# Delta rule's values convolved by token from shifted copies out of HBM, in place of transposing on TensorE

## The chip, the cores and the metric

One Trainium2 chip; the program runs on one of its cores. The metric is the device time of one execution in microseconds (us). The kernel before takes 2355.34 us, the median of 3 runs from 2354.68 to 2355.84. A difference of 0.2% is 4.7 us.

## The reference, cut to what matters

Two layers follow one another on an input of 256 tokens by 2048 features, all in float32. The first is a hybrid layer: a norm, one wide matmul with `w_in`, an mLSTM branch, a gated delta rule branch, a matmul with `w_out` and two gates. The second is an attention and gated-linear-attention layer with a feed-forward part. The change touches the delta rule branch and the last norm of the second layer. The branch first convolves its queries, keys and values along the tokens with four taps for each feature, then takes a silu:

```
def _causal_conv_silu(x, w):                 # x: (1, 256, 3*2048), w: (4, 3*2048)
    xp = jnp.pad(x, ((0, 0), (kw - 1, 0), (0, 0)))
    y = sum(w[j] * xp[:, j:j + s] for j in range(kw))
    return jax.nn.silu(y)
...
qkv = _causal_conv_silu(dn_qkv, dn_conv_w)
dq, dk_, dv_ = jnp.split(qkv, 3, axis=-1)    # 16 heads of 128 each
dq, dk_ = _l2norm(heads(dq)), _l2norm(heads(dk_))
beta = sigmoid(dn_b); g = -exp(dn_a_log) * softplus(dn_a + dn_dt_bias)
h_b = _gated_delta_chunkwise(dq, dk_, heads(dv_), beta, g)
# solves (I + A) [W_v, W_k] = [beta v, ...] with A from k k^T, strictly lower triangular
...
out = _rmsnorm(x, final_norm_w_2)            # end of the second layer
```

Silu of a sum needs each feature's own four taps and the three tokens before. With tokens on partitions a shift by a token crosses partitions; with features on partitions it is a shift along the free dimension.

## The kernel before, in words

The work is a list of 780 half-steps ("halves", `HALVES`), each a 128 by 512 weight pair of rows against the 256 tokens. A half is 12 matmuls on TensorE (PE) of 128x512, three for each product (`product`, lines 1352 to 1354), as weights and activations are each split in a rounded high part and a low rest. ScalarE (ACT) makes the high half of a weight piece (`split` in its program, the 128x1024 copy at line 1380), VectorE (DVE) the low half (`split` in its program, the 128x1024 subtraction at line 1779), and the matmuls of half n wait for the low half of n. The split of half n+3 stands in slot n of both engines' programs (`AHEAD` is 3), behind all other steps of that slot, and its high half waits until the matmuls of half n-1 are done. SyncE (SP) loads the weight pieces, one DMA of 1 MB for two halves, and waits for the splits that free one of three buffers.

All other work is put by `side_table` into the slots between the halves. Each engine runs through the slots in order: in a slot first the side steps that stand there, in the order in which they were put, then (PE) the half's product or (ACT, DVE) the splits. Nothing is reordered, so a step that waits holds up every later split on its engine. PE does its side steps ahead of the product of the same slot. `settle` gives the side steps their homes: 15 blocks of 128x1024 in one arena and four PSUM banks, each handed to the next user with a wait for the last reader.

The delta rule works in four groups of four heads (g = 0 to 3). For each, the jobs `dk`, `dq`, `dv`, `dz` of 8 halves each make keys, queries, values and gate, and `kept` moves each result, tokens on partitions, into the arena. `kept_conv` then puts, for each of `dk`, `dq` and `dv`: `convturn`, 8 transposes on PE (line 944) that bring features onto partitions in PSUM; `convtap`, four ACT copies scaled by the last tap and 12 DVE operations of 128x253 to 128x255 that add the other three; `convsilu`, a tanh on ACT and a 128x1024 operation on DVE. Four DVE-POOL steps matter below; slots are counted from s, the slot behind the first after `dz` ends:

- `dss` (slot s+1): DVE sums up squares, GpSimd (POOL) takes a power, DVE finishes four small operations and goes on to the split. DVE waits for POOL in the middle.
- `dsc` (s+8 to s+10): PE's scores, multiplied by decays on DVE.
- `nout`, `nin`, `dinv` (from s+11): blocks go through HBM to POOL, which inverts small triangles in 63 operations one after another; `tout` on SP (s+24, or s+29 in groups 1 and 3) and `tin` on ACT (s+27 or s+33) bring the inverse back. SP and ACT wait in place.
- `dv` (s+36, or five later in groups 1 and 3): 8 transposes on PE turn the convolved values back to tokens on partitions, and two DVE operations scale them by beta out of PSUM into the block `bv`, which the solve reads.

In groups 0 and 2 the mLSTM scores `mscore` share the slots behind `tin`. In groups 1 and 3, `msq`, `mgated` and `mout` of an mLSTM pair stand at s+29 to s+31: POOL takes a power for `msq` behind `dinv`, DVE then scales (`mgated`), and PE transposes (`mout`). Last of all comes `tail`: for each 128 tokens a sum, a square, a mean, POOL's power, the scaling, and four stores of 128x512 issued by SP.

Of the kernel before, what the change touches and what calls it, by code (L numbers as in the profile page):

```python
# [219 lines left out]
def side_table():  # L220
# [20 lines left out]

    for key in ("dk0",):
        kept_conv(key, END[key])
# [116 lines left out]
def gla_at(put, hp, s, k, v, t):  # L360
# [19 lines left out]
    "conv": ("convturn", "convtap", "convsilu"),  # L380
# [20 lines left out]
for _engine, _names in {  # L401
        "pe": "cols0 cols xturn gate1 fsum rel1 convturn dnorm dsc dX dv du0 dbu du1 do dout chan mdec mscore "
              "mturn mnum mout ggate2 gsum gscore gkend gstate go gout alog aturn apv fturn",
        "act": "xturn sqsum kept tanh convtap convsilu dnorm du0 du1 donorm dout chan mexp mturn msq mout "
               "ggabs ggexp ggln gkend gsq gout aexp aturn apv fturn",
        "dve": "cols xturn kept silu gate0 gate2 fsum rel0 rel1 convtap convsilu dsc dT dX dv dbu do "
               "dgate mdec mm mden mgate mgated yb yhalf ya yres x1w gload ggate0 ggate2 ggate3 gscore ggated anorm res2 res4 fact "
               "fturn fweight",
        "pool": "nscale dss drhs dmask donorm dgate mrhs msq gsq anorm tail"}.items():
    for _name in _names.split():  # L410
        SIGNALS[_engine][_name] = ("",)
# [23 lines left out]
def block_table():  # L435
# [10 lines left out]
    for job in JOBS:  # L446
        key, kind = job[0], kind_of(job[0])
        if kind in KEPT:
            n = number_of(key) if key not in ("gq", "gk") else 0
            last = {"dk": ("pe:convturn", key, 2), "dq": ("pe:convturn", key, 2), "dv": ("pe:convturn", key, 2),  # L450
                    "mv": ("pe:mnum", n), "gv": ("pe:go", n), "av": ("pe:apv", n, 3)}
            live(("raw", key), ("kept", key), last.get(kind, ("pe:chan", key, 2)))
        if kind in ("dk", "dq", "dv"):
            live(("y", key), ("convtap", key, 0), ("pe:dv", n, 1) if kind == "dv" else ("pe:dsc", n, 5))
            live(("th", key), ("convsilu", key), ("dve:convsilu", key))
# [11 lines left out]
    for g in range(4):  # L467
# [10 lines left out]
        live(("bv", g), ("dv", g, 0), ("pe:du1", g))  # L478
# [43 lines left out]
def bank_table():  # L522
# [3 lines left out]
            "dX": "dve", "dv": "dve", "du0": "act", "dbu": "dve", "du1": "act", "do": "dve", "dout": "act",  # L526
# [47 lines left out]
def settle(table, homes):  # L574
# [8 lines left out]
    for row in sorted(table, key=lambda r: place(r[1])):  # L583
# [3 lines left out]
        if row[3] is not None:  # L587
# [19 lines left out]
def _build(nc, ctx, a, out):  # L607
# [29 lines left out]
    t_dram = nc.dram_tensor("delta_inverses", (4, 2 * HB * NSUB, SUB, SUB), F32, kind="Internal").ap()  # L637
    line_dram = nc.dram_tensor("rel_line", (AT_H, 2 * T), F32, kind="Internal").ap()
# [33 lines left out]
    DMAS = {"dma:rel0": 32, "dma:rel1": 16, "dma:gload": 96, "dma:const2": 16,  # L672
            "dma:cout": 16, "dma:cin": 16, "dma:nout": 128, "dma:nin": 64, "dma:unit": 16, "dma:tout": 64, "dma:tin": 64}

    def blk(*name):
        h = BLOCK_HOME[name]
        return arena[:, 2 * KD * T + h * BLK:2 * KD * T + (h + 1) * BLK]
# [27 lines left out]
    def heads(ap, i):  # L705
        return by_head(part(ap, i))

# [141 lines left out]
    def sync_program(e):  # L849
# [81 lines left out]
        for i in range(NT):  # L931
            for n, scaled in ((0, "act:tail:b0"), (3, "dve:tail:b3"), (2, "dve:tail"), (1, "act:tail")):
# [6 lines left out]
    def tensor_program(e):  # L939
# [151 lines left out]
        def dv(g, i):  # L1091
            w.wait_ge(*at("dve:convsilu", f"dv{g}"))
            p, y = open_bank("dv", g, i), blk("y", f"dv{g}")
            for h in range(HB):
                m = turn(p[:, h * P:(h + 1) * P], y[:, h * T + i * P:h * T + (i + 1) * P])
            m.then_inc(sem("pe:dv"))

        def apply_U(g, i, p):
            U, bv = heads(blk("U", g), i), heads(blk("bv", g), i)
# [4 lines left out]
        def du0(g):  # L1104
            w.wait_ge(*at("dve:dY", g, P))
            w.wait_ge(*at("dve:dv", g, 0))
# [216 lines left out]
        def product(idx, tiles=tuple(range(NT))):  # L1323
# [33 lines left out]
            elif idx == NH - 1:  # L1357
# [3 lines left out]
                     ddecay=ddecay, dsc=dsc, dX=dX, dY=dY, dv=dv, du0=du0, dbu=dbu, du1=du1,  # L1361
# [14 lines left out]
    def scalar_program(e):  # L1376
# [20 lines left out]
        def small_inputs(n):  # L1397
# [11 lines left out]
            if n == 6:  # L1409
                for lo, r, name in ((0, 8, "ml_i_bias"), (8, 8, "ml_f_bias"), (16, 16, "dn_a_log"),  # L1410
# [74 lines left out]

        def convsilu(key):
            th = claim("th", key)
            w.wait_ge(*at("dve:convtap", key, 2))
# [54 lines left out]
        def dout(g, i):  # L1543
            w.wait_ge(*at("dve:cols"))
            w.wait_ge(*at("pe:dout", g, i))
            copy(acts[:, KD + g * HB:KD + (g + 1) * HB, i * P:(i + 1) * P], by_head(bank("dout", g, i)),
# [42 lines left out]
        def mout(pr, c):  # L1589
            w.wait_ge(*at("dve:cols"))  # L1590
            w.wait_ge(*at("pe:mout", pr, c))
            p = bank("mout", pr, c)
# [132 lines left out]
        def tail(i):  # L1725
# [5 lines left out]
            for n in range(2):  # L1731
                copy(part(blk("x2", n), i), part(blk("x2", n), i), scale=r[:, i:i + 1]).then_inc(sem("act:tail"))

# [15 lines left out]
        def split_rows(idx):  # L1749
# [3 lines left out]
            if l >= LRING:  # L1753
# [4 lines left out]
                     rel1=rel1, convtap=convtap, convsilu=convsilu, dnorm=dnorm, ddecay=ddecay,  # L1758
# [16 lines left out]
    def vector_program(e):  # L1775
# [83 lines left out]
        def gate1():  # L1859
            p, r = bank("gate1"), scale_of("x")[0]  # L1860
            w.wait_ge(*at("pe:gate1"))
            w.wait_ge(*at("dve:nscale", "x"))
            w.wait_ge(sem("dma:gate_bias"), 64)
# [64 lines left out]

        def convsilu(key):
# [62 lines left out]
        def dv(g, i):  # L1992
            bv, hb = claim("bv", g), stat(NT * HB, "hb", g)
            w.wait_ge(*at("pe:dv", g, i))
            tt(heads(bv, i), by_head(bank("dv", g, i)), over(hb[:, i * HB:(i + 1) * HB], 2, P), ALU.mult
               ).then_inc(sem("dve:dv"))

        def dbu(g):
            b = part(blk("bv", g), 1)
            w.wait_ge(*at("dve:dv", g, 1))  # L2000
# [274 lines left out]
        def tail(i):  # L2275
            b, (r, hr), total = blk("x2", 3), scale_of("r4"), stat(NT, "total", "r4")
            if i == 0:
                w.wait_ge(*at("pe:xturn", "u3", 7))
# [6 lines left out]
            after(e.tensor_reduce(total[:, i:i + 1], acc("r4")[:, i, :], AX, ALU.add))  # L2285
            ts(total[:, i:i + 1], total[:, i:i + 1], 1.0 / D, ALU.mult, EPS, ALU.add).then_inc(sem("dve:tail"))
# [17 lines left out]
        def split_rows(idx):  # L2304
# [6 lines left out]
                     gate2=gate2, fsum=fsum, rel0=rel0, rel1=rel1, convtap=convtap, convsilu=convsilu, dss=dss,  # L2311
# [174 lines left out]
```

## Time and profile before

| | us |
|---|---|
| median of 3 runs | 2355.34 |
| the profiled execution | 2355.34 |
| its span | 2353.5 |
| PE busy | 2342.0 (100%) |
| DVE busy | 1430.4 (61%) |
| ACT busy | 1180.2 (50%) |
| POOL busy | 260.2 (11%) |
| DMA, mean | 183 GB/s |

The span runs from the first to the last instruction of the profiled execution; 1.84 us of its time lie around the span. Busy times are unions of an engine's instructions. A PE that is busy all the time is one that always has a matmul in flight, so a gain has to shorten PE's own list, and a loss has to make PE wait.

### The profile page before, as it was taken

The page shows a single profiled execution, that of the slowest core. Times are in us where ns is not written, and L with a number is a line of the kernel's source. Part 1 is how long each engine was busy: PE and PEld are TensorE (multiplying, and loading weights), DVE is VectorE, ACT ScalarE, POOL GpSimd, SP SyncE. Part 2 cuts the span into 40 slices and gives each one's busy share as a digit, 9 for nine tenths or more (in the row PEclk, how much of TensorE's full clock was granted, in tenths as well). Part 3 has the DMA queues.
Part 4 walks back from the last instruction along what each step waited for, and adds up shares of the span by engine and source line. Part 5 has one row for each costly group of instructions (what it writes and reads, how often), then busy time and mean ns, then how long its engine had stood idle before and what let it go on. Part 6 is the DMA issues. An engine that isn't in the chain of part 4 may idle for free.

```text
span 2353.5 us, 28332 instructions
## 1 busy us (share of the span) xinstructions
PE 2342.0 (100%) x11368; PEld 1928.9 (82%) x11368; DVE 1430.4 (61%) x1708; ACT 1180.2 (50%) x1688; POOL 260.2 (11%) x344
## 2 busy tenths in 40 slices
PE   9999999999999999999999999999999999999998
PEld 7888888888888888888888778788888888888887
DVE  6655665675566555665865556576555455457775
ACT  6544454554445444555645455565444444445664
POOL 0063005306300530000000010000000000000000
PEclk9999999999999999999999999999999999999999
DMA  6565457546545754765675554466656655655554
GB/s 218 192 182 170 145 185 185 174 144 178 169 147 182 184 180 161 233 201 193 214 238 162 164 170 144 143 212 217 195 181 191 192 188 184 193 195 190 191 192 143
DMA packets 241425, 430.80 MB, mean 183 GB/s; under 512 B 32276, under 2 KB 36637, under 8 KB 241294
## 3 DMA queue, kind: packets, MB, share of 16 engines
q1 hardware_dynamic: 228240, 413.45, 54.9%
q10 hardware_dynamic: 13054, 15.54, 2.2%
q8 instruction: 90, 1.47, 0.2%
q14 instruction: 41, 0.34, 0.0%
HBM read 423.66 MB, written 5.29 MB: 182 GB/s over the span
## 4 chain that ended last, share of the span: by engine, by line
PE 99%; ACT 0%; issue 0%; DVE 0%; ACTq 0%; POOLq 0%; POOL 0%; DVEq 0%
PE gemm L1352 30%; PE gemm L1354 30%; PE gemm L1353 30%; PE side L944 3%; PE side L1042 1%; PE side L1275 0%; PE side L1290 0%; PE side L1314 0%; PE side L1101 0%; PE side L1046 0%; PE side L1244 0%; PE side L1158 0%; PE side L1149 0%; PE side L1087 0%; PE side L1067 0%
## 5 line engine op out<-in xcount | busy, mean ns | idle before, releaser
L1779 DVE TENSOR_TENSOR weight_lo<-weight_raw,weight_hi 128x1024 fp32r<-128x1024 f32 x776 | 963.5, 1245 | 732.8 <-ACT weight_hi L1380 730.6
L1380 ACT ACTIVATE weight_hi<-weight_raw 128x1024 fp32r<-128x1024 f32 x780 | 821.4, 1056 | 846.9 <-PE gemm L1354 819.7
L1352 PE MATMUL gemm<-weight_hi,x_hi 128*128 128x512 f32 x2368 | 937.7, 396 | 0.0
L1354 PE MATMUL gemm<-weight_hi,x_lo 128*128 128x512 f32 x2368 | 922.8, 390 | 0.0
L1353 PE MATMUL gemm<-weight_lo,x_hi 128*128 128x512 f32 x2368 | 922.0, 389 | 0.0
L1352 PEld LDWEIGHTS gemm<-weight_hi,x_hi 128*128 128x128 f32 x2368 | 444.7, 188 | 97.2 <-issue 7.9
L1354 PEld LDWEIGHTS gemm<-weight_hi,x_lo 128*128 128x128 f32 x2368 | 444.4, 188 | 94.2
L1353 PEld LDWEIGHTS gemm<-weight_lo,x_hi 128*128 128x128 f32 x2368 | 445.0, 188 | 88.8 <-issue 0.5
L1352 PE MATMUL gemm<-weight_hi,lhs_hi 128*128 128x512 f32 x736 | 287.1, 390 | 0.0
L1354 PE MATMUL gemm<-weight_hi,lhs_lo 128*128 128x512 f32 x736 | 286.4, 389 | 0.0
L1353 PE MATMUL gemm<-weight_lo,lhs_hi 128*128 128x512 f32 x736 | 286.3, 389 | 0.0
L2331 POOL TENSOR_TENSOR stats<-stats,minus_half 128x4 f32<-128x4 f32 (+4 forms) x20 | 28.1, 1407 | 1843.4 <-DVE stats L1782 1843.4
L1354 PEld LDWEIGHTS gemm<-weight_hi,lhs_lo 128*128 128x128 f32 x736 | 138.1, 188 | 28.9
L1352 PEld LDWEIGHTS gemm<-weight_hi,lhs_hi 128*128 128x128 f32 x736 | 138.2, 188 | 28.4
L1353 PEld LDWEIGHTS gemm<-weight_lo,lhs_hi 128*128 128x128 f32 x736 | 138.2, 188 | 28.4
L2331 POOL TENSOR_TENSOR arena<-arena 128x28 f32<-128x28 f32 (+26 forms) x256 | 136.6, 533 | 63.3 <-DMA arena<-delta_blocks 43.6
L1779 DVE TENSOR_TENSOR lhs_lo<-arena,lhs_hi 128x512 fp32r<-128x512 f32 x184 | 126.0, 685 | 0.5 <-ACT lhs_hi L1380 0.5
L1380 ACT ACTIVATE lhs_hi<-arena 128x512 fp32r<-128x512 f32 x184 | 113.3, 616 | 1.1 <-PE gemm L1354 1.1
L1380 ACT ACTIVATE arena<-side 128x512 f32<-128x512 f32 (+1 forms) x77 | 41.3, 575 | 114.1 <-PE side L944 76.8
L944 PEld LDWEIGHTS side<-constants,arena 128*128 128x128 f32 (+3 forms) x646 | 74.8, 141 | 15.6 <-issue 5.1
L944 PE MATMUL side<-constants,arena 128*128 128x128 f32 (+3 forms) x646 | 86.1, 274 | 1.1 <-DVE x_lo L1785 1.0
L1453 ACT ACTIVATE arena<-gemm,stats 128x512 f32<-128x512 f32 x66 | 41.8, 686 | 46.6 <-PE gemm L1354 46.6
(200 smaller groups left out, 1017.4 us busy)
## 6 DMA issues: line engine op xcount, KB each, us to landing
weight_raw<-in_w_in_dram SPq DMA_DIRECT2D x206, 1024.0 KB, 5.1
weight_raw<-in_w_out_dram SPq DMA_DIRECT2D x48, 1024.0 KB, 5.1
weight_raw<-in_w_gate_dram SPq DMA_DIRECT2D x44, 1024.0 KB, 5.2
weight_raw<-in_w_up_dram SPq DMA_DIRECT2D x44, 1024.0 KB, 5.2
weight_raw<-in_w_down_dram SPq DMA_DIRECT2D x44, 1024.0 KB, 5.0
arena<-rel_line ACTq DMA_DIRECT2D x8, 384.0 KB, 6.3
weight_raw<-in_w_in_dram SPq DMA_DIRECT2D x4, 512.0 KB, 6.8
arena<-delta_blocks ACTq DMA_DIRECT2D x16, 128.0 KB, 5.3
```

The source lines that it names most:

```text
L944: return e.transpose(o, i, IDN[0:n, 0:n])
L1042: m = e.matmul(p[:, (h % 2) * T:(h % 2 + 1) * T], yk[:, h * T:h * T + P], y[:, h * T:(h + 1) * T], start=True, stop=True)
L1352: e.matmul(pair[i][:, :], xh[:, s], wh, start=first, stop=False)
L1353: e.matmul(pair[i][:, :], xh[:, s], wl, start=False, stop=False)
L1354: m = e.matmul(pair[i][:, :], xl[:, s], wh, start=False, stop=last)
L1380: return e.activation(o, i, ACT.Copy, scale=scale)
L1453: s = e.activation(part(b, i), pair_of(key)[i][:, :], ACT.Tanh, scale=hr[:, i:i + 1])
L1779: return e.tensor_tensor(o, x, y, op)
L2331: return e.tensor_tensor(o, x, y, op)
```

## The change

It convolves the values with tokens left on partitions. `token_conv` takes the place of `kept_conv` for the `dv` jobs, so `convturn` and `convtap` of `dv` and the transposes of the step `dv` go. For each group ACT issues six DMAs: `vout` writes the kept values to HBM behind three rows of zeros, three `vshift` read them back one, two and three tokens later, and two `vrows` load the four tap rows for the group's 512 features, spread over all partitions. DVE does `vtap` 0 (one 128x1024 multiplication) and `vtap` 1 to 3 (a 128x1024 multiplication and a 128x1024 addition each, the second waiting for the first). `convsilu` of `dv` moves from behind the values to slot s+21. The step `dv` is one 128x1024 DVE multiplication in place, and `bv` goes. The shifted values and tap rows lie in the part of the arena that the last `mout` and `dout` fill later, which therefore wait for the last group's taps; the zero rows are written once near the start. In `tail`, ACT issues two of the four stores, and three of the four partial sums are reduced ahead of time, so that a reduction and a scaling become one small operation.

```
+    def token_conv(g, slot):
+        s = END[f"dz{g}"] + 1
+        put(slot, "kept", f"dv{g}")
+        put(slot + 1, "vout", g)
+        put(s - 5, "vrows", g, 1)
+        put(s - 3, "vshift", g, 1)
+        put(s - 2, "vtap", g, 0)
+        put(s - 0, "vtap", g, 1)
+        put(s + 10, "vrows", g, 0)
+        put(s + 12, "vshift", g, 2)
+        put(s + 15, "vtap", g, 2)
+        put(s + 16, "vshift", g, 3)
+        put(s + 19, "vtap", g, 3)
+        put(s + 21, "convsilu", f"dv{g}")
...
-        for key in (f"dk{g}", f"dq{g}", f"dv{g}"):
+        for key in (f"dk{g}", f"dq{g}"):
             if key != "dk0":
                 kept_conv(key, END[key])
+        token_conv(g, END[f"dv{g}"])
         put(END[f"dz{g}"], "tanh", f"dz{g}")
...
-        put(s + 36, "dv", g, 0), put(s + 36, "dv", g, 1)
+        put(s + 36, "dv", g)
...
-        def dv(g, i):                                  # PE
-            w.wait_ge(*at("dve:convsilu", f"dv{g}"))
-            p, y = open_bank("dv", g, i), blk("y", f"dv{g}")
-            for h in range(HB):
-                m = turn(p[:, h * P:(h + 1) * P], y[:, h * T + i * P:h * T + (i + 1) * P])
-            m.then_inc(sem("pe:dv"))
...
+        def vtap(g, z):                                # DVE
+            y = claim("y", f"dv{g}") if z == 0 else blk("y", f"dv{g}")
+            if z == 0:
+                w.wait_ge(*at("dma:vrows1", g))
...
+                tt(by_tile(y), by_tile(blk("raw", f"dv{g}")), over(tap_row(g, 0), 1, NT), ALU.mult).then_inc(sem("dve:vtap"))
+            else:
+                S = by_tile(blk("shifted", g, z))
+                w.wait_ge(*at("dve:vtap", g, z - 1))
+                w.wait_ge(*at(f"dma:vrows{1 if z == 1 else 0}", g))
+                w.wait_ge(*at(f"dma:vshift{z}", g))
+                after(tt(S, S, over(tap_row(g, z), 1, NT), ALU.mult))
+                tt(y, y, blk("shifted", g, z), ALU.add).then_inc(sem("dve:vtap"))
...
-        def dv(g, i):                                  # DVE
-            bv, hb = claim("bv", g), stat(NT * HB, "hb", g)
-            w.wait_ge(*at("pe:dv", g, i))
-            tt(heads(bv, i), by_head(bank("dv", g, i)), over(hb[:, i * HB:(i + 1) * HB], 2, P), ALU.mult
-               ).then_inc(sem("dve:dv"))
+        def dv(g):
+            y, hb = units(blk("y", f"dv{g}")), stat(NT * HB, "hb", g)
+            w.wait_ge(*at("dve:convsilu", f"dv{g}"))
+            w.wait_ge(*at("dve:dss:ck", g))
+            tt(y, y, over(hb, 2, P), ALU.mult).then_inc(sem("dve:dv"))
...
+        def vout(g):                                   # ACT
+            w.wait_ge(*at("act:kept", f"dv{g}"))
+            w.wait_ge(*at("dve:kept", f"dv{g}"))
+            load(s_dram[g, CONV - 1:CONV - 1 + T, :].rearrange("(t p) n -> p t n", p=P),
+                 by_tile(blk("raw", f"dv{g}")), "dma:vout")
+        def vshift(g, j):
+            w.wait_ge(*at("dma:vout", g))
+            w.wait_ge(sem("dma:zero_rows"), 16)
+            load(by_tile(claim("shifted", g, j)),
+                 s_dram[g, CONV - 1 - j:CONV - 1 - j + T, :].rearrange("(t p) n -> p t n", p=P), f"dma:vshift{j}")
...
-            after(e.tensor_reduce(total[:, i:i + 1], acc("r4")[:, i, :], AX, ALU.add))
-            ts(total[:, i:i + 1], total[:, i:i + 1], 1.0 / D, ALU.mult, EPS, ALU.add).then_inc(sem("dve:tail"))
+            stt(total[:, i:i + 1], acc("r4")[:, i, 3:4], 1.0 / D, rest[:, i:i + 1], ALU.mult, ALU.add).then_inc(sem("dve:tail"))
```

## Rows read from the trace of the kernel before

**Rows 1.** The page: PE's busy time, and the chain by engine.
```profile
PE 2342.0 (100%) x11368; PEld 1928.9 (82%) x11368; DVE 1430.4 (61%) x1708; ACT 1180.2 (50%) x1688; POOL 260.2 (11%) x344
...
PE 99%; ACT 0%; issue 0%; DVE 0%; ACTq 0%; POOLq 0%; POOL 0%; DVEq 0%
```

**Rows 2.** The chain, group 0's `convturn` and `dv` transposes: start us, us, what.
```profile
93.24 0.87 PE side L944 x8
...
234.09 1.02 PE side L944 x8
```

**Rows 3.** Timeline around `dss`, groups 0 and 3, DVE, POOL, PE: start us, us, instruction.
```profile
117.88 1.22 DVE L1779 TENSOR_TENSOR weight_lo<-weight_raw,weight_hi 128x1024 fp32r<-128x1024 f32 x1
119.02 0.17 DVE L1782 TENSOR_SCALAR stats<-stats 128x16 f32<-128x16 f32 x1
...
125.12 1.21 DVE L1779 TENSOR_TENSOR weight_lo<-weight_raw,weight_hi 128x1024 fp32r<-128x1024 f32 x1
...
119.26 2.91 POOL L2331 TENSOR_TENSOR stats<-stats,minus_half 128x16 f32<-128x16 f32 x1 [85.00 <-DVE stats L1782]
...
126.41 0.39 PE L1354 MATMUL gemm<-weight_hi,x_lo 128*128 128x512 f32 x1
126.63 0.39 PE L1352 MATMUL gemm<-weight_hi,x_hi 128*128 128x512 f32 x1
...
769.57 1.21 DVE L1779 TENSOR_TENSOR weight_lo<-weight_raw,weight_hi 128x1024 fp32r<-128x1024 f32 x1
...
771.16 0.39 PE L1352 MATMUL gemm<-weight_hi,x_hi 128*128 128x512 f32 x1
```

**Rows 4.** Groups by line and shape: DVE, both inputs in SBUF: busy us, mean ns.
```profile
L1779 DVE TENSOR_TENSOR arena<-arena 128x1024 f32<-128x1024 f32 x7 | 8.5, 1218 | 0.0
```

**Rows 5.** Timeline of `dinv` on POOL, groups 0 and 1, single operations beside DVE.
```profile
162.68 35.80 POOL L2331 TENSOR_TENSOR arena<-arena 128x1024 f32<-128x1024 f32 x63 [9.82 <-DMA arena<-delta_blocks]
...
395.76 38.83 POOL L2331 TENSOR_TENSOR arena<-arena 128x1024 f32<-128x1024 f32 x63 [12.15 <-DMA arena<-delta_blocks]
...
421.36 0.68 DVE L1785 SCALAR_TENSOR_TENSOR arena<-arena,gemm 128x512 f32<-128x512 f32 x1
421.50 0.32 POOL L2331 TENSOR_TENSOR arena<-arena 128x60 f32<-128x60 f32 x1
...
428.79 0.28 POOL L2331 TENSOR_TENSOR arena<-arena 128x49 f32<-128x49 f32 x1
...
429.28 1.23 DVE L1779 TENSOR_TENSOR weight_lo<-weight_raw,weight_hi 128x1024 fp32r<-128x1024 f32 x1 [1.43 <-ACT weight_hi L1380]
429.50 1.14 POOL L2331 TENSOR_TENSOR arena<-arena 128x42 f32<-128x42 f32 x1
```

**Rows 6.** Timeline behind `dinv`, group 0: `tout`, `tin`, low half, product of half 65.
```profile
199.25 2.62 SPq L900 DMA_DIRECT2D delta_inverses<-arena  x4
...
203.26 1.83 ACTq L1536 DMA_DIRECT2D arena<-delta_inverses  x4
...
207.40 1.23 DVE L1779 TENSOR_TENSOR weight_lo<-weight_raw,weight_hi 128x1024 fp32r<-128x1024 f32 x1 [7.15 <-ACT weight_hi L1380]
...
209.29 0.48 PE L1352 MATMUL gemm<-weight_hi,x_hi 128*128 128x512 f32 x1
```

**Rows 7.** Timeline behind `dinv`, group 1: `msq` on POOL, `mgated`, `mout`.
```profile
435.72 1.01 POOL L2331 TENSOR_TENSOR stats<-stats,minus_half 128x4 f32<-128x4 f32 x1 [0.41 <-DVE stats L1782]
...
438.51 1.65 DVE L1785 SCALAR_TENSOR_TENSOR arena<-side,stats,arena 128x256 f32<-128x256 f32 x4
...
441.52 1.03 PE L944 MATMUL side<-constants,arena 128*128 128x128 f32 x8
```

**Rows 8.** DMA issues by line: KB each, median us from issue to landing.
```profile
arena<-x ACTq DMA_DIRECT2D x4, 512.0 KB, 4.1
```

**Rows 9.** The last stores' issues on SP: duration ns min/median/max.
```profile
L934 SPq DMA_DIRECT2D out_dram<-arena x8: 332/437/457, 2344.4 to 2349.7; - x8
```

**Rows 10.** Stretches: us, busy times, granted clock, DMA share, GB/s.
```profile
2349.20:2353.50 4.30, 0.00 (x0) 0.00 (x0) 0.00 (x0) 0.00 (x0) 0.00 (x0) 0.50 0.74 244
```

More of the change, by code:

```diff
@@ L379 @@
     "scalars": ("gate0", "gate1", "gate2", "fsum", "rel0", "rel1"),
-    "conv": ("convturn", "convtap", "convsilu"),
+    "conv": ("convturn", "convtap", "convsilu"), "vconv": ("vrows", "vout", "vshift", "vtap"),
     "delta": ("dnorm", "dss", "drhs", "ddecay", "dmask", "dsc", "dinv", "dT", "dX", "dY", "dv", "du0",
@@ L405 @@
                "ggabs ggexp ggln gkend gsq gout aexp aturn apv fturn",
-        "dve": "cols xturn kept silu gate0 gate2 fsum rel0 rel1 convtap convsilu dsc dT dX dv dbu do "
+        "dve": "cols xturn kept silu gate0 gate2 fsum rel0 rel1 vtap convtap convsilu dsc dT dX dv dbu do "
                "dgate mdec mm mden mgate mgated yb yhalf ya yres x1w gload ggate0 ggate2 ggate3 gscore ggated anorm res2 res4 fact "
@@ L449, in block_table @@
             n = number_of(key) if key not in ("gq", "gk") else 0
-            last = {"dk": ("pe:convturn", key, 2), "dq": ("pe:convturn", key, 2), "dv": ("pe:convturn", key, 2),
+            last = {"dk": ("pe:convturn", key, 2), "dq": ("pe:convturn", key, 2),
                     "mv": ("pe:mnum", n), "gv": ("pe:go", n), "av": ("pe:apv", n, 3)}
-            live(("raw", key), ("kept", key), last.get(kind, ("pe:chan", key, 2)))
+            if kind == "dv":
+                live(("raw", key), ("kept", key), ("dve:vtap", n, 0), ("dma:vout", n))
+                live(("y", key), ("vtap", n, 0), ("pe:du1", n))
+                for z in range(1, CONV):
+                    live(("shifted", n, z), ("vshift", n, z), ("dve:vtap", n, z), home=NBLK + 7)
+                for z in range(2):
+                    live(("taps", n, z), ("vrows", n, z), ("dve:vtap", n, 1 if z else 3), home=NBLK + 3)
+            else:
+                live(("raw", key), ("kept", key), last.get(kind, ("pe:chan", key, 2)))
+        if kind in ("dk", "dq"):
+            live(("y", key), ("convtap", key, 0), ("pe:dsc", n, 5))
         if kind in ("dk", "dq", "dv"):
-            live(("y", key), ("convtap", key, 0), ("pe:dv", n, 1) if kind == "dv" else ("pe:dsc", n, 5))
             live(("th", key), ("convsilu", key), ("dve:convsilu", key))
@@ L586, in settle @@
         free = [h for h in range(homes) if h not in kept and (h not in now or done(now[h]) < start)]
-        if row[3] is not None:
+        if row[3] is not None and row[3] >= homes:
+            h = row[3]
+            assert h not in now or done(now[h]) < start, ("taken", row[0], now[h])
+        elif row[3] is not None:
             assert row[3] in free, ("taken", row[0], now[row[3]])
@@ L706, in heads, with tap_row @@
         return by_head(part(ap, i))
+    def tap_row(g, j):
+        r = CONV - 1 - j
+        return part(blk("taps", g, r // 2), r % 2)
     def by_tile(ap):
@@ L931, in sync_program @@
         for i in range(NT):
-            for n, scaled in ((0, "act:tail:b0"), (3, "dve:tail:b3"), (2, "dve:tail"), (1, "act:tail")):
+            for n, scaled in ((3, "dve:tail:b3"), (2, "dve:tail")):
                 w.wait_ge(*at(scaled, i))
@@ L1409, in small_inputs @@
             if n == 6:
+                load(s_dram[:, 0:CONV - 1, :].rearrange("g r n -> r g n"), over(xfer[0:CONV - 1, 0:NC], 1, 4), "dma:zero_rows")
                 for lo, r, name in ((0, 8, "ml_i_bias"), (8, 8, "ml_f_bias"), (16, 16, "dn_a_log"),
@@ L1591, in mout @@
             w.wait_ge(*at("pe:mout", pr, c))
+            if pr == 3:
+                w.wait_ge(*at("dve:vtap", 3, CONV - 1))
             p = bank("mout", pr, c)
@@ L1732, in tail @@
                 copy(part(blk("x2", n), i), part(blk("x2", n), i), scale=r[:, i:i + 1]).then_inc(sem("act:tail"))
+            for n, scaled in ((0, "act:tail:b0"), (1, "act:tail")):
+                w.wait_ge(*at(scaled, i))
+                load(out[0, i * P:(i + 1) * P, n * NC:(n + 1) * NC], part(blk("x2", n), i), "dma:store")
         def split(idx):
@@ L1862, in gate1 @@
             w.wait_ge(*at("dve:nscale", "x"))
+            w.wait_ge(sem("dma:zero_rows"), 16)
             w.wait_ge(sem("dma:gate_bias"), 64)
```

43 lines of the change are left out of this document (30 added, 13 removed).

## The prediction

> **What bounds the kernel now.** I read the page's busy times first: PE is busy for the whole span, and the chain of waits that ended last is PE in 99 of 100 parts [rows 1]. So there are two kinds of change that move the end: work taken off PE's own list, and an input that now comes too late for PE. All else is free. The chain's rows by line give the first kind: the work on PE that goes. For the second kind I looked in the timelines of DVE and POOL for the halves whose low part ends just ahead of their matmuls. Most low parts are several us early. There are two families of tight places, and the change puts DVE work ahead of both of them: the half behind `dss`, where DVE waits for POOL [rows 3], and the places behind `dinv`, where DVE or PE waits for POOL's long list [rows 6, 7].
>
> **What goes: 8.2 us.** The `convturn` of a value job is 0.87 us of PE, and the transposes of the step `dv` are 1.02 us [rows 2]. Both stand on the chain as PE work that nothing overlaps, once in each group: 4 x 1.89 = 7.56 us. In the tail SP issues four stores one behind another for each 128 tokens, 437 ns each in the middle [rows 9]; with ACT beside it the last store is issued at least one position earlier, 0.44 us. The separate scaling that becomes part of another operation is one small DVE operation fewer on the tail's chain, 0.17 us by the nearest row [rows 3]. Together 0.6 us, between 0 (the last transfer's landing is unchanged) and 1.3 (two positions and two operations). The sum is 8.2 us.
>
> **What comes ahead of `dss`: 8.1 us.** Take group 0, where s = 35. `vtap` 1 stands in slot s, behind the low part of half 37 and ahead of `silu`, the low part of 38 and `dss`. It is a multiplication and an addition of 128x1024 with both inputs in SBUF; such an operation takes 1218 ns [rows 4], and the next DVE operation starts 1.14 us after the start of the one before (117.88 to 119.02 [rows 3]). The addition waits for the multiplication. So the step takes about 1.22 + 1.14 = 2.4 us. From there on DVE has no idle time that could take it in, but for the 2.9 us in which it waits for POOL, and that wait moves along: DVE's squares, POOL's power of 2.91 us, four small DVE operations and the low part of half 39, which starts at 125.12 and ends at 126.33. PE's first matmul that needs it starts at 126.63, so the slack is 0.30 us. The stall is 2.4 - 0.3 = 2.1 us. In group 3 the same two instants are 770.78 and 771.16, a slack of 0.38 and a stall of 2.0 us; groups 1 and 2 show the same slack as group 3. Sum: 2.1 + 3 x 2.0 = 8.1 us. The other bound is 0, if the step found idle time; the upper one is 2 x 1.22 with no overlap, 4 x 2.1 = 8.4 us.
>
> **What comes beside `dinv`: 14.0 us.** POOL's 63 operations follow one another without a gap, and what they take depends on DVE. A POOL operation takes 0.28 us alone, 0.32 beside a DVE operation that reads PSUM, and 1.14 beside a low part, whose two inputs lie in SBUF: 0.86 us more [rows 5]. The new DVE operations read SBUF alone. In slots s+15 to s+21 they are five: two each of `vtap` 2 and 3, and `convsilu` of the values, which ran ahead of this stretch before. I count 0.86 us for each. Bounds: 0, as beside the PSUM row, and 1.22 us, if POOL stands still for the whole of a DVE operation.
>
> In even groups POOL's end has a slack of its own. `tout` on SP, then `tin` on ACT bring the inverse back, ACT stands in `tin` meanwhile, and its high part behind `tin` releases the low part that starts at 207.40 after 7.15 us of idle [rows 6]. Half 65 starts on PE at 209.29, the low part ends at 208.63: 0.66 us. A `dinv` that grows also keeps one more low part inside it: DVE's last operation ahead of this idle time began at about 200.25 - 1.22 = 199.03, beside the end of `dinv` at 198.48, so one slot's low part more falls in. Six operations make 6 x 0.86 = 5.2 us, less 0.66: 4.5 us, twice 9.0.
>
> In odd groups `dinv` is followed by POOL's `msq` after 0.41 us of idle time, by `mgated` on DVE and by `mout` on PE: `mgated` ends at 438.51 + 1.65 = 440.16, and PE starts `mout` at 441.52, 1.36 us later [rows 7]. Five operations make 4.3 us, less 0.41 and 1.36: 2.5 us, twice 5.0. With the bounds for one operation, the sum over all groups goes from 0 to 2 x (6 x 1.22 - 0.66) + 2 x (5 x 1.22 - 1.77) = 22.0 us. I take 0.86, as it was measured for this pair of engines on operands that both lie in SBUF.
>
> The Trainium skill, page "SBUF — State Buffer", section "Who interferes with whom", says that a VectorE instruction with two SBUF inputs contends with GpSimd reading SBUF, and that the one issued second waits for the first to end. By that rule a POOL operation would wait out up to all of a 1.22 us DVE operation. It would give the upper bound above; the rows agree on which operands collide, and give 0.86.
>
> **What costs nothing, and its cover.** Matmuls follow one another 0.22 us apart (126.41 and 126.63 [rows 3]), so a half takes 12 x 0.22 = 2.6 us. The split in slot n is for half n+3 and may start when half n-1 is done: a low part has three halves, 7.9 us, for two operations of at most 1.23 us [rows 5], which leaves 5.4 us of slack where no step waits. `vtap` 0 takes 1.22 us of that two slots before `vtap` 1, and `vtap` 2 and 3 take 2.4 us each; they price through POOL alone. `convsilu` in slot s+21 moves one operation within such slack. The step `dv` becomes one operation of about 1.22 us in place of two that read PSUM; the solve waits for the inverse, which is later. ACT issues six DMAs more per group, and `zero_rows` once; each takes ACT about 0.44 us, as on SP [rows 9], out of the same 5.4 us. A 512 KB load on ACT's queue lands 4.1 us after its issue [rows 8]; `vshift` 1 is issued three slots, some 8 us, ahead of `vtap` 1, and `vshift` 2 and 3 three slots ahead of theirs, so that no tap waits. `vshift` 3 reuses a place and waits on ACT for DVE's `vtap` 2, one slot earlier in order; what queues behind it, a high part, has a slot to spare. If a landing took twice as long, a tap would wait for about 0.1 us and no more. `vshift` 2 stands on ACT's queue just ahead of the `nin` that feeds POOL: 0 if the rings share their bandwidth, 4.1 us per group if `nin` is served behind it; I take 0, as some 12 MB come in addition to a stream of 183 GB/s over 2.3 ms (430 MB). SP's own queue is not passed by the moved step; its `tout` only waits for POOL longer, with the weight loads queued behind it, which are a buffer of two halves, some 5 us, ahead.
>
> **Sum.** 8.1 + 9.0 + 5.0 - 8.2 = +13.9 us. The profiled execution's span of 2353.5 becomes 2367.4, and with the 1.84 us around it 2369.2 us; that execution stands at the median of the runs shown, so nothing is corrected.
>
> **Rivals.**
> *The taps are covered (faster).* The mechanism is DVE's idle time: 2.65 us of it stand ahead of the low part of half 37, a place that one slot more would give `vtap` 1, and each tap in `dinv` may fall where POOL is between operations. It decides if `vtap` 1 delays the low part of 39 by under 0.30 us and POOL loses under 0.13 us for each new operation (0.66 / 5). Then the gain of 8.2 stays: 2347.1 us. For it speaks DVE's share of 61% [rows 1]; against it the order inside slot s and the unbroken list of POOL.
> *POOL is not slowed.* The new operations cost POOL nothing that arrives, and only the stall behind `dss` is left: 8.1 - 8.2 = -0.1, so 2355.2 us. For it speaks that five collisions could fall in part on the slack; against it 1.14 beside 0.28 us [rows 5].
> *PE's clock falls in the new waits.* The granted clock of the last stretch is 0.50, the lower of the two levels (1.2 GHz), some 4 us after PE's last matmul [rows 10], and the stalls behind `tin` are of that length. A half at the lower level takes 5.4 instead of 2.7 us, so one or two slow halves at two or more of these places add 6 to 11 us: 2375 to 2380 us. Against it: the shorter stalls are 2 us long. The Trainium skill, page "TensorE: Matmul & The Clock Gate", section "HAM oscillation — how this bites in real kernels", describes matmul streams that lose their full clock in gaps; no stretch within the work shows it here.
> *The shifted load delays `nin`.* POOL starts later by 1 to 4.1 us in each group, which adds to every stall: 4 x 2 = 8 us in the middle, 2377 us.
>
> **How the numbers follow.** The forecast gets 0.60, the taps covered 0.12, POOL not slowed 0.12, the clock 0.08 and the late `nin` 0.08. The likeliest's own range is 2363 to 2376 us, from 0.5 to 1.1 us for a collision and one collision more or fewer in each group. The range that should hold the time 8 times in 10 reaches down to the second rival and up to the last, 2354 to 2378 us; it leaves out the first rival and part of the clock's. What a measurement of this kernel can't tell from no change is 0.2%, 4.7 us, thus 2350.6 to 2360.1: faster 0.12 (the first rival), same 0.12 (the second), slower 0.76 (the others).
>
> **What would show it.** PE's waits ahead of the products of halves 39, 111, 167 and 239, about 2 us each, with DVE named as releaser; about 4.5 us ahead of 65 and 193; about 2.5 us ahead of the `mout` that follows `dinv` in groups 1 and 3; `dinv` itself about 40 to 41 us long in group 0 for 35.8, and 43 in group 1 for 38.8. POOL's operations beside `vtap` should show 1.1 us and more. If `dinv` keeps its length, the third step is wrong; if half 39 doesn't wait, the second; if `nin` lands later, the last rival holds; a granted clock below 1 in a wait speaks for the third.

## The result and the profile after

The changed kernel takes 2375.86 us, the median of 4 runs (2373.86 to 2376.81), for 2355.41 us before (4 runs, 2354.68 to 2355.84): 1.0086 times as long, 95% interval 1.0073 to 1.0099. That is 20.5 us slower; the forecast was 13.9 us slower. The profiled execution is the shortest of the four, 2373.86 us with a span of 2372.0, which is 18.5 us more than the span before.

First the page of the changed kernel: busy times, and the chain that ended last by engine.

```profile
PE 2341.7 (99%) x11304; PEld 1925.2 (81%) x11304; DVE 1455.1 (61%) x1684; ACT 1174.4 (50%) x1672; POOL 280.0 (12%) x344
...
PE 82%; POOL 7%; issue 5%; DVE 2%; DMA 1%; ACT 1%; SPq 1%; ACTq 0%; POOLq 0%; DVEq 0%
```

Against [rows 1] the share of PE in the chain has gone from 99 to 82 of 100 parts, and POOL, which was not in it, has 7. POOL is busy 20 us longer with the same 344 instructions. What PE waited for is in the view of waits of the same kernel (engine and line, who ended the wait: us in total, times, longest):

```profile
PE gemm L1379 <- DVE weight_lo L1834: 16.9, 7, 4.7
PE side L978 <- DVE arena L1840: 2.7, 2, 1.4
```

The view of waits of the kernel before has no low part of a weight among PE's waits. Where they stand is told by the start of each half's first matmul in the two traces: the difference between after and before grows or shrinks in steps. All steps above 0.3 us, added up by cause, for the changed kernel's profile and for that of a second execution (`r1_changed_again`, below):

| cause, halves | forecast, us | after, us | again, us |
|---|---|---|---|
| matmuls that are gone (27, 71, 99, 148, 155, 199, 227, 276) | -7.6 | -6.96 | -6.92 |
| low part behind `dss` late (39, 111, 167, 239) | +8.1 | +8.45 | +8.42 |
| low part behind `tin` late (65, 193) | +9.0 | +9.36 | +10.76 |
| `mout` behind `dinv` late (138, 266) | +5.0 | +3.17 | +4.29 |
| slow matmuls behind a wait | not in the sum | +4.94 | +5.97 |
| the rest, the end among it | -0.6 | -0.5 | -0.3 |
| span | +13.9 | +18.5 | +22.2 |

**Behind `dss`.** DVE in the changed kernel, from the low part of half 37 to that of 39, and PE's first matmul of half 39 (start us, us, instruction, idle before and its releaser):

```profile
114.43 1.23 DVE L1834 TENSOR_TENSOR weight_lo<-weight_raw,weight_hi 128x1024 fp32r<-128x1024 f32 x1 [2.59 <-ACT weight_hi L1407]
115.57 2.48 DVE L1834 TENSOR_TENSOR arena<-arena 128x1024 f32<-128x1024 f32 x2
117.96 1.28 DVE L1840 SCALAR_TENSOR_TENSOR arena<-arena,gemm 128x512 f32<-128x512 f32 x2
119.16 1.22 DVE L1834 TENSOR_TENSOR weight_lo<-weight_raw,weight_hi 128x1024 fp32r<-128x1024 f32 x1
...
123.49 1.08 DVE L1837 TENSOR_SCALAR stats<-stats 128x8 f32<-128x8 f32 x2 [2.95 <-POOL stats L2404]
...
126.40 4.33 DVE L1834 TENSOR_TENSOR weight_lo<-weight_raw,weight_hi 128x1024 fp32r<-128x1024 f32 x3
...
127.67 0.50 PE L1379 MATMUL gemm<-weight_hi,x_hi 128*128 128x512 f32 x1 [1.93 <-DVE weight_lo L1834]
```

The second row is `vtap` 1, the idle time that could have taken it in stands one row above it, and behind it nothing is idle but the wait for POOL, as long as in [rows 3].

**Beside POOL's inverse.** The inverse of group 0, and one POOL operation beside one of `vtap` 2, in the changed kernel:

```profile
164.24 40.97 POOL L2404 TENSOR_TENSOR arena<-arena 128x1024 f32<-128x1024 f32 x63 [10.19 <-DMA arena<-delta_blocks]
...
176.92 1.31 DVE L1834 TENSOR_TENSOR arena<-arena 128x1024 f32<-128x1024 f32 x1
...
177.23 1.13 POOL L2404 TENSOR_TENSOR arena<-arena 128x48 f32<-128x48 f32 x1
```

40.97 for 35.80 us in [rows 5]: 5.2 us, as six operations of 0.86 us make. In group 1 it is 43.36 us for 38.83, 4.5 us, for five operations and 4.3 us forecast. The POOL operation ends 0.13 us behind DVE's (178.36 and 178.23). What follows in group 0, as in [rows 6]:

```profile
205.96 2.63 SPq L934 DMA_DIRECT2D delta_inverses<-arena  x4
...
209.97 1.83 ACTq L1584 DMA_DIRECT2D arena<-delta_inverses  x4
...
214.10 1.23 DVE L1834 TENSOR_TENSOR weight_lo<-weight_raw,weight_hi 128x1024 fp32r<-128x1024 f32 x1 [12.47 <-ACT weight_hi L1407]
...
215.38 0.80 PE L1379 MATMUL gemm<-weight_hi,x_hi 128*128 128x512 f32 x1 [4.67 <-DVE weight_lo L1834]
215.98 0.63 PE L1380 MATMUL gemm<-weight_lo,x_hi 128*128 128x512 f32 x1
216.41 0.63 PE L1381 MATMUL gemm<-weight_hi,x_lo 128*128 128x512 f32 x1
216.83 0.63 PE L1379 MATMUL gemm<-weight_hi,x_hi 128*128 128x512 f32 x1
```

**The clock.** The last rows stand 0.43 us apart, where matmuls follow one another 0.22 us apart in [rows 3]. Stretches of the changed kernel by the view of windows (us, busy time of PE, PEld, DVE, ACT and POOL with counts, granted clock, DMA share, GB/s), behind the waits at halves 39, 65, 167 and 193:

```profile
127.60:130.60 3.00, 2.93 (x13) 2.42 (x14) 3.00 (x3) 0.00 (x0) 0.92 (x1) 1.00 0.59 159
...
215.30:219.80 4.50, 4.42 (x12) 3.54 (x13) 3.58 (x5) 2.78 (x3) 0.00 (x0) 0.62 0.70 228
...
548.70:553.30 4.60, 4.48 (x13) 3.54 (x14) 4.32 (x4) 0.00 (x0) 0.97 (x1) 0.63 0.74 228
553.30:556.00 2.70, 2.70 (x13) 2.22 (x12) 1.23 (x1) 1.06 (x1) 0.00 (x0) 1.00 1.39 139
...
637.70:642.20 4.50, 4.47 (x13) 3.52 (x14) 3.60 (x5) 2.72 (x3) 0.00 (x0) 0.62 0.73 235
```

0.62 is a mean over a stretch that is partly at the lower level, 1.2 GHz: six to eight matmuls that stand 0.40 to 0.43 us apart, and then full clock again. At half 65 PE starts at the lower level; at 193 and 167 the first three or four matmuls behind the wait are still 0.23 to 0.34 us apart, and the clock falls only then. One such fall costs 1.6 to 1.7 us (the next half starts by so much later), and there are three. The profiles without new waits behind half 0 (the kernel before, and of the runs below `e6_tin_later`, `d3_reduction` and `e4_tail_alone`) have no such stretch.

### The profile page after: what moved, and what is told of

Read it like the earlier page. It is cut to its first block, busy times and chain, and to the rows that moved or that the text cites. A ratio compares the mean times of both kernels' runs of the same rounds, so it can differ in the third digit from the quotient of the medians.

```text
span 2372.0 us, 28217 instructions
## 1 busy us (share of the span) xinstructions
PE 2341.7 (99%) x11304; PEld 1925.2 (81%) x11304; DVE 1455.1 (61%) x1684; ACT 1174.4 (50%) x1672; POOL 280.0 (12%) x344
## 4 chain that ended last, share of the span: by engine, by line
PE 82%; POOL 7%; issue 5%; DVE 2%; DMA 1%; ACT 1%; SPq 1%; ACTq 0%; POOLq 0%; DVEq 0%
PE gemm L1379 25%; PE gemm L1381 25%; PE gemm L1380 25%; POOL arena L2404 7%; PE side L978 2%; DMA arena<-delta_blocks 1%; DVE weight_lo L1834 1%; POOL stats L2404 1%; PE side L1076 0%; DMA delta_blocks<-arena 0%; DVE arena L1834 0%; PE side L1302 0%; ACT weight_hi L1407 0%; DVE stats L1837 0%; PE side L1317 0%
## 5 line engine op out<-in xcount | busy, mean ns | idle before, releaser
L2404 POOL TENSOR_TENSOR arena<-arena 128x28 f32<-128x28 f32 (+26 forms) x256 | 156.6, 612 | 62.0 <-DMA arena<-delta_blocks 42.2
L978 PEld LDWEIGHTS side<-constants,arena 128*128 128x128 f32 (+1 forms) x582 | 67.5, 141 | 17.6 <-issue 4.8
L978 PE MATMUL side<-constants,arena 128*128 128x128 f32 (+1 forms) x582 | 77.5, 274 | 3.6 <-DVE arena L1840 2.7
```

Of the source, the lines that this page charges most:

```text
L978: return e.transpose(o, i, IDN[0:n, 0:n])
L2404: return e.tensor_tensor(o, x, y, op)
```

## The experiments

Each was run beside the kernel before on the same chip; ratios are to that kernel. Slots are counted from s as above.

**`vtap` 0 and 1 earlier.** The edit:

```
-        put(s - 5, "vrows", g, 1)
-        put(s - 3, "vshift", g, 1)
-        put(s - 2, "vtap", g, 0)
-        put(s - 0, "vtap", g, 1)
+        put(s - 7, "vrows", g, 1)
+        put(s - 6, "vshift", g, 1)
+        put(s - 4, "vtap", g, 0)
+        put(s - 3, "vtap", g, 1)
```

> The changed kernel with vtap 0 and 1 moved from slots s-2 and s to s-4 and s-3 (their loads three slots earlier), nothing else. Theory: the 2.1 us waits ahead of halves 39, 111, 167 and 239 come from vtap 1 standing in the run of DVE work without idle time that ends in dss; in s-3 it meets idle time, so the four waits (8.45 us) go, and with them the slow matmuls behind half 167 (1.7 us): 2375.9 falls to about 2365.7 us, while halves 65 and 193 and the two mout still wait as before. Rival 1: DVE has no room for the tap anywhere in these slots; the wait moves to another half and the time stays within 1 us of 2375.9. Rival 2: the slow matmuls don't hang on this wait; 2367.4 us, with a fall of the clock somewhere else.

Measured: 2367.11 us, ratio 1.0048 (1.0036 to 1.0061; the kernel before took 2357.34 there). Half 39 starts right behind 38 again, and at 39, 111, 167 and 239 the steps of 2.1 us are gone. In this profile the slow matmuls are behind halves 65 and 193 and, new, behind the wait at 138. So the first stall is shown, and its price. The time is that of rival 2, with a fall of the clock somewhere else; the wait at half 138, 1.6 us in the changed kernel, was 2.3 us here.

**The taps in front of the inverse.** The edit to `vtap` 2 and 3 and `convsilu`:

```
-        put(s + 10, "vrows", g, 0)
-        put(s + 12, "vshift", g, 2)
-        put(s + 15, "vtap", g, 2)
-        put(s + 16, "vshift", g, 3)
-        put(s + 19, "vtap", g, 3)
-        put(s + 21, "convsilu", f"dv{g}")
+        put(s + 1, "vrows", g, 0)
+        put(s + 1, "vshift", g, 2)
+        put(s + 4, "vtap", g, 2)
+        put(s + 5, "vshift", g, 3)
+        put(s + 7, "vtap", g, 3)
+        put(s + 9, "convsilu", f"dv{g}")
```

> The changed kernel with vtap 2, vtap 3 and convsilu of the values moved from slots s+15, s+19 and s+21, beside POOL's inverse, to s+4, s+7 and s+9 ahead of it (their loads to s+1 and s+5); vtap 1 stays. Theory: DVE's operations from SBUF lengthen POOL's inverse, by 5.1 us in group 0 and 4.5 us in group 1; without them it takes 36.5 and 39.5 us again, and the stalls at halves 65/66, 138, 193/194 and 266 (15.8 us with their slow matmuls) go: about 2360.1 us. Rival 1: the added transfers slow POOL; they still run in front of its input, the inverse stays at 40 us or more and the time above 2370. Rival 2: in the new place the taps slow POOL's masks and DVE's scores instead, so the inverse starts later by 1 to 3 us and half of the stall stays: about 2366 us.

> Both moves at once: vtap 0 and 1 in s-4 and s-3, vtap 2, vtap 3 and convsilu in s+4, s+7 and s+9. Theory: all waits that the change added go, its 7.0 us of matmuls saved and 0.5 us at the end stay: 2355.4 - 7.5 = 2347.9 us, faster than the kernel before. Rival: the taps and their transfers cost something wherever they stand (contention in the weight stream or in POOL's masks): 2352 to 2357 us, no faster than before.

Measured: 2386.24 us, ratio 1.0119 (1.0102 to 1.0135), and with both moves 2375.05 us, 1.0076 (1.0064 to 1.0089). Both expectations failed on the time. The inverse itself did what the theory says: without the taps it took 36.3 us in group 0 and 38.9 in group 1, with both moves 36.0 and 38.5. But PE now waits in another place, for the scores. PE's waits with both moves:

```profile
PE side L1076 <- DVE arena L1834: 15.4, 4, 5.2
PE gemm L1379 <- DVE weight_lo L1834: 4.0, 3, 2.0
```

And DVE's third tap in group 0, in the timeline of the same kernel:

```profile
145.17 3.55 DVE L1834 TENSOR_TENSOR arena<-arena 128x1024 f32<-128x1024 f32 x2 [9.08 <-DMA arena<-before_convolution]
```

ACT issued that load at 130.15, so it took 15 us to land, where the median of these loads is 3.8 us in the changed kernel. DVE stood in `vtap` 3 for 9 us, and `dsc`, whose results PE's banks wait for, is queued behind it. This is rival 2 of the expectation for `e2_taps_off_inverse` in kind (DVE's scores late, then POOL's input), but by a late load and not by POOL's masks. In the same stretch ACT waits 6.5 us for a weight load too. The kernel before, which has none of the new loads, has such a stretch at the same place: its weight loads issued at 129.5 and 131.9 us took 13.0 and 13.2 us to land, about 5 us elsewhere. So the new loads were put where loads were late already; what makes them late there is open.

**The third tap behind the scores.** As the last kernel, with these places:

```
+        put(s - 2, "vrows", g, 0)
+        put(s - 2, "vshift", g, 2)
+        put(s + 4, "vtap", g, 2)
+        put(s + 7, "vshift", g, 3)
+        put(s + 12, "vtap", g, 3)
+        put(s + 14, "convsilu", f"dv{g}")
```

> vtap 0 and 1 in s-4 and s-3 as in e3_both, vtap 2 in s+4 (its loads from s-2), but vtap 3 behind the scores in s+12 (its load from s+7) and convsilu in s+14, all ahead of POOL's inverse, which starts some 12 us behind the scores. In e3_both the third tap waited 9 us for a load that took 15 us to land, and held the scores behind it on DVE. Theory: with the tap behind the scores that wait costs nothing, the inverse keeps the 36.5 and 39 us of the kernel before, no half waits: 7.5 us below the kernel before, about 0.9968 of its time. Rival 1: the late load is made late by the added traffic itself, which also delays the weights or the blocks for POOL: the inverse starts 2 us or more later against PE and halves 65 and 193 wait: -3 to 0 us. Rival 2: DVE has no room for a tap and the silu between the scores and the inverse: a wait at halves 48 to 52, no gain.

Measured: 2349.70 us (7 runs, 2348.29 to 2353.59), ratio 0.9973 (0.9962 to 0.9985): faster than the kernel before, by some 6 us. Its profiled execution is the longest, 2353.59 us: POOL's inverse starts 3.0 us later against PE in group 0 (164.72 for 162.68 us, with PE 1.0 us earlier), and PE waits 2.6 us at half 65, with slow matmuls behind it, and 2.0 us at 193. That is rival 1 in part.

**One slot for `tin`.** The kernel of the last experiment, and the changed kernel itself, each with:

```
-        put(s + (29 if g % 2 else 24), "tout", g), put(s + (33 if g % 2 else 27), "tin", g)
+        put(s + (29 if g % 2 else 24), "tout", g), put(s + (33 if g % 2 else 28), "tin", g)
```

> e5_between with tin one slot later in the even groups (s+28 in place of s+27). In e5_between POOL's input still comes some 2 us later against PE and halves 65 and 193 wait 2.6 and 2.0 us, one of them with slow matmuls (1.5 us) behind it. Theory: the wait is only that of ACT in tin, and PE needs the inverse itself much later; with the split of half 65 ahead of tin the slack grows by one half, 2.7 us, and the waits go: 7.5 us below the kernel before, about 0.9968. Rival: the wait moves on to half 66 or to PE's use of the inverse, and the time stays at that of e5_between, 0.9973 to 0.998.

> The changed kernel with only tin one slot later in the even groups. Theory: the inverse is as long as in the changed kernel (41 us) and ACT leaves tin at the same time, but the half behind it is 66, which PE wants 2.8 us later: the waits of 4.9 and 4.5 us shrink to about 2.1 us ahead of halves 66 and 194, with slow matmuls behind them or not: 5.6 to 9 us less, 2367 to 2370 us, the stalls at 39, 111, 138, 167, 239 and 266 as before. Rival: it is PE's own use of the inverse that is late; nothing gained, 2375.9.

Measured: 2348.60 us (2346.85 to 2349.51), ratio 0.9964 (0.9952 to 0.9977), for the first, and 2375.20 us (2371.10 to 2376.35), 1.0073 (1.0060 to 1.0087), for the second. The first has the lowest median of this study, though its interval overlaps that of the last experiment. Its chain by engine, on the page:

```profile
PE 99%; ACT 0%; issue 0%; DVE 0%; ACTq 0%; POOLq 0%; POOL 0%; DVEq 0%
```

And its inverse of group 0, in the timeline:

```profile
161.46 36.16 POOL L2404 TENSOR_TENSOR arena<-arena 128x1024 f32<-128x1024 f32 x63 [10.12 <-DMA arena<-delta_blocks]
```

Behind half 0 no half waits that did not wait before; the steps against the kernel before are the eight of the matmuls that are gone, 0.77 to 1.25 us each, 6.96 us together. In group 0 that is no test of the slot, as the inverse began only 0.3 us later against PE than in the kernel before; in group 2 it began 2.4 us later, and half 193 did not wait, where it had waited 2.0 us in the last experiment with an inverse 2.8 us later. In the second kernel the expectation failed: the waits at 65 and 193 went, but half 66 waited 3.8 us and 194 2.7 us. In group 0 the inverse began 1.4 us later against PE than in the changed kernel's profile (166.73 for 164.24 us, with PE 1.1 us later), and in group 2 it took a microsecond longer (42.16 us). What these two waits had shrunk by, 2.9 us, the clock took: it fell five times, behind the waits at 39, 66, 167, 194 and 239, for 9.1 us in place of 4.9. With an inverse of 41 us the slot gains nothing that the interval can tell.

**POOL beside DVE, by itself.** The kernel before, with one more DVE operation in each of the slots s+15 to s+20 (`DUMMY` holds them) and no transfers; each kernel has one of the three lines. C is a block of constants, S a part of the arena that is unused then:

```
+            if slot in DUMMY:
+                after(tt(S, C, C, ALU.mult))                              # d2
+                after(ts(S, C, 0.5, ALU.mult))                            # d1
+                after(e.tensor_reduce(S[:, :, 0], C, AX, ALU.add))        # d3
```

> The kernel before with one added DVE operation (128x1024, product of constants, both inputs in SBUF, result unused) in each of the slots s+15 to s+20 of the four groups; no transfers, nothing else. Theory: six such operations beside POOL's inverse lengthen it by 6 x 0.86 = 5.2 us in every group (36.5 to about 41.7 us in group 0, 39.6 to 44.7 in group 1) and PE waits some 4.5 us ahead of halves 65 and 193 and some 3 us ahead of mout at 138 and 266: about 2370 us, to 2374 with the clock's falls. Rival: the inverse is slowed by the shifted loads' traffic, not by DVE: 36.5 us and 2355.4.

> As d2_two_inputs, but the six added DVE operations of each group have one SBUF input (128x1024 times a number) in place of two. Theory: only a DVE operation with two SBUF inputs holds POOL up; the inverse stays at 36.5 us in group 0 and 39.6 in group 1 and the time at 2355 to 2357. Rival: any DVE operation on SBUF of this size does; 41.7 and 44.7 us, and about 2380 us.

> As d1_one_input, but the six added DVE operations of each group are sums of 128x1024 constants down to 128x2, one SBUF input. In d1_one_input the inverse took 38.6 us in group 0, 2.7 us more than before: a product with a number takes DVE only 0.76 us for 128x1024, and the POOL operation beside it took 0.6 us. Theory A: what holds POOL is the fast form of an operation with one input or a second input; a sum, at 1 us or more, has neither, and the inverse stays within 0.5 us of 35.9 and 38.9 us, the time at 2355 to 2357. Theory B: any DVE operation on SBUF holds POOL until it ends; with operations of 1 us and more the inverse takes 3 us more or beyond and the time is above 2364.

Measured, one execution each: 2380.3, 2364.45 and 2356.46 us. The inverse of group 0 in the three, with a DVE operation that was added and a POOL operation beside it:

```profile
164.59 41.56 POOL L2335 TENSOR_TENSOR arena<-arena 128x1024 f32<-128x1024 f32 x63 [11.20 <-DMA arena<-delta_blocks]
...
169.26 1.32 DVE L1779 TENSOR_TENSOR arena<-constants 128x1024 f32<-128x1024 f32 x1
...
169.57 1.11 POOL L2335 TENSOR_TENSOR arena<-arena 128x30 f32<-128x30 f32 x1
```

```profile
163.87 38.57 POOL L2335 TENSOR_TENSOR arena<-arena 128x1024 f32<-128x1024 f32 x63 [11.04 <-DMA arena<-delta_blocks]
...
169.94 0.76 DVE L1782 TENSOR_SCALAR arena<-constants 128x1024 f32<-128x1024 f32 x1
...
170.23 0.58 POOL L2335 TENSOR_TENSOR arena<-arena 128x29 f32<-128x29 f32 x1
```

```profile
164.62 34.89 POOL L2335 TENSOR_TENSOR arena<-arena 128x1024 f32<-128x1024 f32 x63 [10.88 <-DMA arena<-delta_blocks]
...
170.43 1.22 DVE L2324 TENSOR_REDUCE arena<-constants 128x2 f32<-128x1024 f32 x1
...
170.70 0.27 POOL L2335 TENSOR_TENSOR arena<-arena 128x29 f32<-128x29 f32 x1
```

Six operations with two inputs lengthen the inverse to 41.6 us (group 1: 44.5), what the expectation gave, without any transfer: the traffic is not the cause. The time is 6 us above the expectation, because PE waited 6.4 and 5.2 us at 65 and 193 and 2.7 and 3.1 us at 138 and 266, with slow matmuls behind each, another 6.7 us. The second expectation, that one input costs nothing, fell: the product with a number held POOL too, to the end of DVE's shorter operation, and the inverse took 2.8 us more. The sum, as long as a two-input operation, let POOL run on at 0.27 us: theory A of the third. Its inverse took 34.89 us in group 0 and 39.40 in group 1, 0.9 less and 0.6 more than before and so outside the half microsecond expected; with `tail` alone changed, below, it is 35.26 and 39.37, so such differences come without any added operation. The Trainium skill, page "SBUF — State Buffer", section "Who interferes with whom", names both: an operation with two SBUF inputs, and a one-input operation like tensor_scalar in a two-port mode, while a reduction never contends on this chip. The three runs agree on which of them hold POOL up.

**The change in `tail` alone**, as in the diff:

> The kernel before with only the change in tail (ACT issues two of the four stores, three partial sums reduced ahead of time). Theory: 0.5 us less behind the last matmul, as the trace of the changed kernel shows; bounds 0 and 1.3 us. Rival: the end is the landing of the last store and stays: 0.

Measured: 2354.99 for 2355.61 us, ratio 0.9998 (0.9990 to 1.0007). The half microsecond can't be told from nothing here.

**The changed kernel again.**

> The changed kernel once more, for a second profile. Theory: the waits at halves 39, 65, 111, 138, 167, 193, 239 and 266 come back within 0.3 us each, and so does the lower clock behind the two longest (65 and 193); behind the waits of 2 us it comes by chance, so another set of them has it, and each fall is worth 1.6 to 1.7 us. Rival: the falls of the clock hang on the place: half 167 again, and no other of the short waits.

Measured: 2377.57 us; the steps are in the table. The four waits behind `dss` came back within 0.1 us. Those behind the inverse came back longer by 0.3 to 1.1 us, so the first part of the expectation held for one family only. Slow matmuls stood behind 65 and 193 again, and among the short waits behind half 111 in place of 167:

```profile
215.60:221.10 5.50, 5.37 (x13) 4.23 (x14) 4.58 (x6) 2.83 (x3) 0.00 (x0) 0.50 0.70 233
368.10:372.70 4.60, 4.46 (x13) 3.57 (x14) 4.33 (x4) 0.00 (x0) 0.98 (x1) 0.63 0.74 228
552.50:555.80 3.30, 3.16 (x14) 2.63 (x15) 3.30 (x4) 0.11 (x1) 0.98 (x1) 1.00 0.59 184
```

So the place does not decide it. Behind the four waits of 2 us the clock fell once in each profile of the changed kernel, and three times in those of `e2_taps_off_inverse` and `e7_changed_tin_later`; what decides is open.

## Why the prediction was right and where it was not

- *Behind `dss`*: 8.1 us forecast, 8.45 measured, and the waits went when the tap moved to idle time (`e1_tap1_early`). The slack of 0.30 and 0.38 us and the 2.4 us of the step were read rightly.
- *The length of the inverse*: 5.2 and 4.3 us forecast, 5.2 and 4.5 measured. Six added operations by themselves gave the same (`d2_two_inputs`). The row's 0.86 us was the price. By the Trainium skill, page "SBUF — State Buffer", section "Who interferes with whom", the operation issued second waits for the first to end, and the trace agrees: the POOL operation ended 0.13 us behind DVE's. It had begun 0.3 us behind it and would have taken 0.28 us anyway, so less than the whole 1.22 us was added.
- *Even groups*: 9.0 forecast, 9.36 and 10.8 measured. The start of the inverse, which the sum took as fixed, varies by up to a microsecond against PE: in groups 0 and 2 it came 0.4 us later and 0.1 us earlier in the first profile, and 0.7 and 0.9 us later in the second.
- *Odd groups*: 5.0 forecast, 3.17 and 4.29 measured. The term was too large by its slack. It took the 0.41 us of idle time ahead of `msq` from group 1 [rows 7] for both groups; in group 3 of the kernel before it is 1.05 us:

```profile
848.20 1.01 POOL L2331 TENSOR_TENSOR stats<-stats,minus_half 128x4 f32<-128x4 f32 x1 [1.05 <-DVE stats L1782]
```

  From the end of the inverse to `mout`, 2.2 us of delay were taken in in group 1 and 2.8 us in group 3, for 1.77 us forecast (in the first profile the inverse ends 12.0 and 22.6 us later than before, `mout` starts 9.8 and 19.75 us later). The start of the inverse did the rest: in the first profile it came 0.8 and 0.7 us earlier against PE (in group 1 7.4 us later than before, with PE 8.3 us later), in the second 0.7 us later and 0.2 us earlier.
- *What goes*: 7.56 us forecast, 6.96 measured. The 1.02 us of the transposes in `dv` [rows 2] gave back 0.85 us in three groups and 1.25 in group 1, where a wait for a bank went with them; those of `convturn` gave 0.8 of 0.87 us. Of the 0.6 us in `tail` nothing can be told from the noise (`e4_tail_alone`).
- *The clock*: the step that failed. The forecast's sum had no term for it; the fall stood among the rivals as a case with a chance of 0.08, for stalls of 4.5 us only. It came in both profiles of the changed kernel, behind both waits of 4.5 to 5.5 us and behind one of four waits of 2 us, and is 4.9 and 6.0 us, most of what the forecast lacks. Its size was also off: not one or two whole halves at 5.4 us, but 8 to 13 matmuls at 0.43 us, 1.6 to 2.5 us for a fall. A wait on PE should have been priced with what follows it. The Trainium skill, page "TensorE: Matmul & The Clock Gate", section "HAM oscillation — how this bites in real kernels", tells of streams that go on at the lower clock behind a gap, and the rows agree; here the clock fell behind a wait of 1.92 us at half 167, while half 39, which had waited 1.93 us, kept it. That the median lies inside the likeliest's own range of 2363 to 2376 us is luck: the range was drawn for dearer collisions, and these cost what was forecast.
- *`nin` behind the shifted load*: in the first profile the inverse of group 0 began 0.4 us later against PE, 1.6 us after the one before with PE 1.2 us later, and those of the other groups 0.1 to 0.8 us earlier. The rival's price of 2 us in each group did not appear.

## What to carry to other kernels

Work that is moved off a full engine is paid where it lands: not by the busy share of the engine that takes it (61% here), but by the chain of waits that runs through each slot it stands in. A list on GpSimd that something waits for should have next to it on VectorE only operations that leave it alone, which here were reductions and operations that read PSUM; the others belong in the stretches where GpSimd waits for data. The same edit with its taps in such places was 0.27% faster than the kernel before in place of 0.86% slower, and 0.36% with one slot more for `tin`.

## What was not expected of the hardware

- A product of 128x1024 with a number, one SBUF input, took 0.76 us on DVE and held POOL's operations to its end (0.58 for 0.28 us); a sum of the same operand took 1.22 us and did not.
- A DVE operation is held in its turn: the first one added beside the inverse's opening operation took 3.18 us with two inputs (for 1.3) and 2.49 us with one (for 0.76); a sum there took its usual 1.21 us.
- A 512 KB load took 15 us to land beside weight loads that were late themselves; the median of these loads in the changed kernel is 3.8 us. The kernel before has weight loads of 13 us in the same stretch, for 5 us elsewhere.
- PE's clock fell behind waits of 1.9 us in some executions, at changing places, for 8 to 13 matmuls.
